# Attention's unit end: cross-partition sums and broadcasts by DMA through DRAM instead of f32 products on TensorE

### Which function is being tuned?

```python
def diff_attention(q, k, v, lam, lam_init, subln_w):
    ...
        p = jax.nn.softmax(sc, axis=-1).reshape(b, ATT_HEADS, 2, Q_BLOCK, s)
        a = p[:, :, 0] - lam * p[:, :, 1]
        return jnp.einsum('bhqk,bkhe->bqhe', a.astype(v.dtype), v)
    ...
    o = rmsnorm(o, subln_w) * (1.0 - lam_init)

    # in reference():
    mix = jnp.concatenate([att, ssm], axis=-1) @ w_out[l]
    x = x + g1 * mix
```

### What was edited?

The f32 products of the unit end go. The four rows of softmax sums are written to DRAM, read back as a 32x64 tile, added and inverted there, written again and read back broadcast to 128 partitions. The squares are split into three bf16 parts by VectorE and summed by three bf16 products with ones of 32 columns, at key tile 23 of the next unit. The sums go through DRAM to a 32x48 tile; ScalarE makes 1/rms at key tile 31; the result goes through DRAM to a broadcast tile that scales attT in the unit after. All these transfers are issued by SyncE's one queue, which also loads w_ada. The copies out of PSUM come in the order sums, first half, second half (before: first half, second half, sums). The last unit's end is done between the projection's tiles, the gate rows come first on TensorE, and the products for the norm's columns move behind tile 1. The first FFN weights are loaded into the space of `adas`, once the gate and column products have read it. The diff, cut to its core:

```diff
+    def sp_sums(u):
+
+        sp.wait_ge(o_cp.s, o_cp.at(3 * u))
+        for k in range(4):
+            sp.dma_start(out=c.esum_d[u, k:k + 1, :], in_=dsum[32 * k:32 * k + 1, :]).then_inc(sum_out.s, 16)
+        sp.wait_ge(sum_out.s, sum_out.at(4 * u + 3))
+        if u > 0:
+            sp.wait_ge(rr_ok.s, rr_ok.at(u - 1))
+        sp.dma_start(out=t4[:], in_=c.esum_d[u].rearrange("k (p j) -> p k j", j=16)).then_inc(sum_in.s, 16)
+
+    def sp_recip(u):
+        sp.wait_ge(rr_ok.s, rr_ok.at(u))
+        sp.dma_start(out=c.erec_d[u].rearrange("k (p j) -> p k j", j=16), in_=rr[:]).then_inc(rr_out.s, 16)
+        sp.wait_ge(rr_out.s, rr_out.at(u))
+        if u > 0:
+            sp.wait_ge(sq_ok.s, sq_ok.at(u - 1))
+        sp.dma_start(out=r12[:], in_=c.erec_d[u].unsqueeze(0).to_broadcast([128, 2, 512])).then_inc(rr_in.s, 16)
+
+    def sp_ms(u):
+        sp.wait_ge(ms_cp.s, ms_cp.at(u))
+        for k in range(3):
+            sp.dma_start(out=c.ems_d[u, k:k + 1, :], in_=msq[32 * k:32 * k + 1, :]).then_inc(ms_out.s, 16)
+        sp.wait_ge(ms_out.s, ms_out.at(3 * u + 2))
+        if u > 0:
+            sp.wait_ge(ms_ok.s, ms_ok.at(u - 1))
+        sp.dma_start(out=m3[:], in_=c.ems_d[u].rearrange("k (p j) -> p k j", j=16)).then_inc(ms_in.s, 16)
+
+    def sp_rstd(u):
+        sp.wait_ge(a_rs.s, a_rs.at(u))
+        sp.dma_start(out=c.ers_d[u].rearrange("(p j) -> p j", j=16), in_=rs[:]).then_inc(rs_out.s, 16)
+        sp.wait_ge(rs_out.s, rs_out.at(u))
+        if u > 0:
+            sp.wait_ge(at_ok.s, at_ok.at(u - 1))
+        sp.dma_start(out=rsb[:], in_=c.ers_d[u:u + 1, :].to_broadcast([128, 512])).then_inc(rs_in.s, 16)
+
...
-        for i in range(16):
-            if i >= 2:
-                sp.wait_ge(ada_s.s, ada_s.at(8 * (i - 2) + 7))
-            sp.dma_start(out=wab[i % 2][:], in_=wav[:, :, 2048 + i * 256:2048 + (i + 1) * 256]).then_inc(w_in[i % 2].s, 16)
+        sp_ada(0); sp_ada(1)
+        for u in range(NU - 1):
+            sp_sums(u)
+            sp_recip(u)
+            sp_ada(2 * u + 2)
+            sp_ms(u)
+            sp_ada(2 * u + 3)
+            sp_rstd(u)
+        sp_sums(NU - 1)
 
...
+    def pe_ms(u, b):
+
+        pe.wait_ge(sq_ok.s, sq_ok.at(u))
+        for k in range(3):
+            ins = pe.matmul(b[32 * k:32 * k + 32, :], lhsT=ones_b[:, 0:32], rhs=sqs[:, k, :], start=True, stop=True)
+        ins.then_inc(ms_mm.s, 1)
 
...
                 pe.wait_ge(v_in[kt // 8].s, v_in[kt // 8].at(0))
             for sub in range(2):
                 if kt == 0 and u > 0 and sub == 1:
-                    pe.wait_ge(o_cp.s, o_cp.at(3 * u - 3))
+                    pe.wait_ge(o_cp.s, o_cp.at(3 * u - 2))
                 pe.matmul(bank(sub, u)[:, :], lhsT=vA[:, kt, h * 128:(h + 1) * 128], rhs=PT[i % NPT][:, sub * 512:(sub + 1) * 512], start=kt == 0, stop=kt == 31)
             if kt % 2 == 1:
                 if kt == 1 and u > 0:
-                    pe.wait_ge(o_cp.s, o_cp.at(3 * u - 2))
+                    pe.wait_ge(o_cp.s, o_cp.at(3 * u - 1))
                 for k in range(4):
                     src = PT[(i - 1 + k // 2) % NPT][:, (k % 2) * 512:(k % 2 + 1) * 512]
...
-            if u > 0 and kt in (4, 9, 16, 23):
-                epi(u - 1, (4, 9, 16, 23).index(kt))
+            if u > 0 and kt == 23:
+                pe_ms(u - 1, bank(3, u))
...
+    def act_rstd(u):
+        if u > 0:
+            act.wait_ge(rs_out.s, rs_out.at(u - 1))
+        act.activation(out=rs[:], in_=rs[:], func=AF.Ln)._wait_ge(ms_ok.s, ms_ok.at(u)).then_inc(a_ln.s, 1)
+        act.activation(out=rs[:], in_=rs[:], func=AF.Exp, scale=-0.5)._wait_ge(a_ln.s, a_ln.at(u)).then_inc(a_rs.s, 1)
+
...
-            if u > 0 and kt == 19:
-                rstd(u - 1)
-        rstd(NU - 1)
+            if u > 0 and kt == 31:
+                act_rstd(u - 1)
 
...
+    def dve_copy(u):
+        dve.wait_ge(pv_rd.s, pv_rd.at(16 * u + 15))
+        if u == 0:
+            dve.wait_ge(c.ssm_ev.s, c.ssm_ev.at(16))
+        else:
+            dve.wait_ge(sq_ok.s, sq_ok.at(u - 1))
+            dve.wait_ge(sum_out.s, sum_out.at(4 * u - 1))
+            dve.wait_ge(ms_out.s, ms_out.at(3 * u - 1))
+        if u > 1:
+            dve.wait_ge(at_ok.s, at_ok.at(u - 2))
+        for role, dst in ((2, dsum), (0, o1s[u % 2]), (1, o2)):
+            dve.tensor_copy(out=dst[:], in_=bank(role, u)[:, :]).then_inc(o_cp.s, 1)
+
+    def dve_recip(u):
+        dve.wait_ge(sum_in.s, sum_in.at(u))
+        if u > 0:
+            dve.wait_ge(rr_out.s, rr_out.at(u - 1))
+        step(dve.tensor_tensor(out=rr[:], in0=t4[:, 0:2, :], in1=t4[:, 2:4, :], op=ALU.add))
+        step(dve.reciprocal(out=rr[:], in_=rr[:])._wait_ge(c.dstep.s, c.nd))
+        dve.tensor_scalar(out=rr[:, 1, :], in0=rr[:, 1, :], scalar1=c.nlam[0:32, :], scalar2=None, op0=ALU.mult)._wait_ge(c.dstep.s, c.nd).then_inc(rr_ok.s, 1)
+
+    def dve_mix(u, k):
+
+        o1 = o1s[u % 2]
+        if k == 0:
+            dve.wait_ge(rr_in.s, rr_in.at(u))
+            dve.wait_ge(o_cp.s, o_cp.at(3 * u + 2))
+            if u > 0:
+                dve.wait_ge(ms_mm.s, ms_mm.at(u - 1))
+            step(dve.tensor_tensor(out=o1[:], in0=o1[:], in1=r12[:, 0, :], op=ALU.mult))
+            step(dve.tensor_tensor(out=o2[:], in0=o2[:], in1=r12[:, 1, :], op=ALU.mult))
+        elif k == 1:
+            step(dve.tensor_tensor(out=o1[:], in0=o1[:], in1=o2[:], op=ALU.add)._wait_ge(c.dstep.s, c.nd))
+            step(dve.tensor_tensor(out=sq[:], in0=o1[:], in1=o1[:], op=ALU.mult)._wait_ge(c.dstep.s, c.nd))
+        elif k == 2:
+            step(dve.tensor_copy(out=sqs[:, 0, :], in_=sq[:])._wait_ge(c.dstep.s, c.nd))
+            step(dve.tensor_tensor(out=sq[:], in0=sq[:], in1=sqs[:, 0, :], op=ALU.subtract)._wait_ge(c.dstep.s, c.nd))
+        else:
+            step(dve.tensor_copy(out=sqs[:, 1, :], in_=sq[:])._wait_ge(c.dstep.s, c.nd))
+            dve.tensor_tensor(out=sqs[:, 2, :], in0=sq[:], in1=sqs[:, 1, :], op=ALU.subtract)._wait_ge(c.dstep.s, c.nd).then_inc(sq_ok.s, 1)
+
+    def dve_ms_copy(u, b):
+        dve.wait_ge(sum_out.s, sum_out.at(4 * u + 3))
+        dve.tensor_copy(out=msq[0:96, :], in_=b[0:96, :])._wait_ge(ms_mm.s, ms_mm.at(u)).then_inc(ms_cp.s, 1)
+
+    def dve_ms(u):
+        dve.wait_ge(ms_in.s, ms_in.at(u))
+        if u > 0:
+            dve.wait_ge(rs_out.s, rs_out.at(u - 1))
+        step(dve.tensor_tensor(out=rs[:], in0=m3[:, 0, :], in1=m3[:, 1, :], op=ALU.add))
+        step(dve.tensor_tensor(out=rs[:], in0=rs[:], in1=m3[:, 2, :], op=ALU.add)._wait_ge(c.dstep.s, c.nd))
+        dve.tensor_scalar(out=rs[:], in0=rs[:], scalar1=1.0 / 128, scalar2=EPS, op0=ALU.mult, op1=ALU.add)._wait_ge(c.dstep.s, c.nd).then_inc(ms_ok.s, 1)
+
+    def dve_att(u):
+        qg, h = units[u]
+        dve.wait_ge(rs_in.s, rs_in.at(u))
+        dve.scalar_tensor_tensor(out=attT[:, h, qg * 512:(qg + 1) * 512], in0=o1s[u % 2][:], scalar=c.sub8[:, 0:1], in1=rsb[:], op0=ALU.mult,
+                                 op1=ALU.mult).then_inc(at_ok.s, 1)
+
     def dve_prog():
-        for u, (qg, h) in enumerate(units):
-            aux = bank(3, u + 1)
-            for i in ((2 * u - 2, 2 * u - 1) if 1 <= u < 9 else ()):
-                dve_ada(i)
+        for u in range(NU):
             if u == HU:
                 dve_halo()
...
+            dve_copy(u)
+            if u < NU - 1:
+                if u < 8:
+                    dve_ada(2 * u)
+                if u > 0:
+                    dve_att(u - 1)
+                dve_recip(u)
+                if u < 8:
+                    dve_ada(2 * u + 1)
+                for k in range(4):
+                    dve_mix(u, k)
+                dve_ms_copy(u, bank(3, u + 1))
+                dve_ms(u)
+            else:
+                dve_att(u - 1)
...
         sp.dma_start(out=brow[0][:], in_=c.bada_d[:, 2 * D:3 * D].to_broadcast([128, D])).then_inc(b_in[0].s, 16)
         for t in range(4):
             sp.dma_start(out=xt[t][:], in_=c.x_d[t * 128:(t + 1) * 128, :]).then_inc(x_in[t].s, 16)
+        c.last_recip_io()
         sp.dma_start(out=brow[1][:], in_=c.bada_d[:, 5 * D:6 * D].to_broadcast([128, D])).then_inc(b_in[1].s, 16)
-        sp.dma_start(out=xh[:], in_=c.x_d[NOWN:NOWN + 1, :]).then_inc(xh_in.s, 16)
         for t in range(16):
             sp.wait_ge(x1_ok.s, x1_ok.at(t))
             if t + 4 < 16:
                 sp.dma_start(out=xt[t % 4][:], in_=c.x_d[(t + 4) * 128:(t + 5) * 128, :]).then_inc(x_in[t % 4].s, 16)
             sp.dma_start(out=c.x1s_d[t * 128:(t + 1) * 128, :], in_=x1t[t % 8][:]).then_inc(x1_out[t % 8].s, 16)
+            if t == 6:
+                c.last_ms_io()
+            if t == 8:
+                c.last_rstd_io()
+            if t == 9:
+                sp.wait_ge(c.sq_ok.s, c.sq_ok.at(c.NU - 1))
+                sp.dma_start(out=xh[:], in_=c.x_d[NOWN:NOWN + 1, :]).then_inc(xh_in.s, 16)
 
     def pool_prog():
-        pool.wait_ge(c.at_ok.s, c.at_ok.at(c.NU - 1))
...
         if t == 0:
```

(163 more changed lines are left out.)

30 lines of the change are left out of this document (15 added, 15 removed).

### What did one profiled run look like?

How to read it: one execution, slowest core, us unless ns; L and a number is a source line. 1 busy time by engine, 2 the same in 40 slices (tenths; PEclk the granted TensorE clock), 3 DMA queues, 4 the chain that set the end, 5 groups by cost and what they waited for, 6 DMA issues and landing times.

```text
span 1861.9 us, 26577 instructions; the slowest of 8 cores (1840.4 to 1861.9 us)
## 1 busy us (share of the span) xinstructions
PE 1690.3 (91%) x9747; PEld 737.0 (40%) x9747; DVE 957.5 (51%) x1296; ACT 1047.1 (56%) x1415; POOL 161.0 (9%) x180
## 2 busy tenths in 40 slices
PE   4899899887777599999999999998989999999998
PEld 1566555333333222232222222233554444444433
DVE  1133568659987425545544342346545553455534
ACT  0345677535545688868888888862334441245411
POOL 0000010111111000000000000000013320022200
PEclk8899999999989799989999999998999999999999
DMA  9955172231000381211110000017449993388712
GB/s 245 191 158 186 18 89 26 67 93 20 24 20 24 108 215 46 78 60 46 46 46 1 1 1 1 1 51 200 141 80 112 109 113 80 115 79 79 68 69 91
DMA packets 180509, 148.74 MB, mean 80 GB/s; under 512 B 112417, under 2 KB 160161, under 8 KB 179874
## 3 DMA queue, kind: packets, MB, share of 16 engines
q0 software_dynamic: 118608, 40.92, 20.5%
q1 hardware_dynamic: 57618, 101.93, 17.8%
q10 hardware_dynamic: 4160, 4.19, 0.8%
HBM read 160.14 MB, written 27.79 MB: 101 GB/s over the span
## 4 chain that ended last, share of the span: by engine, by line
PE 77%; DVE 10%; issue 5%; ACT 4%; DMA 3%; SPq 1%; POOL 0%; DVEq 0%; ACTq 0%; POOLq 0%
PE ps L1648 13%; PE ps L2078 8%; PE ps L2059 8%; PE ps L2067 8%; PE ps L1622 8%; PE ps L158 5%; PE ps L1654 4%; PE ps L453 4%; PE ps L1034 3%; PE ps L1849 3%; DVE adas L1711 2%; DMA wabh<-w_ada 2%; PE ps L431 1%; PE ps L415 1%; PE ps L1027 1%
## 5 line engine op out<-in xcount | busy, mean ns | idle before, releaser
L1692 ACT ACTIVATE PT<-ps 128x1024 bf16<-128x1024 f32 x512 | 501.6, 1021 | 96.1 <-PE ps L1622 77.7
L1648 PE MATMUL ps<-PT,vA 128*128 128x512 bf16 x1024 | 315.2, 388 | 7.0 <-DVE o L1737 7.0
L1622 PE MATMUL ps<-qT,kT 64*128 64x512 bf16 x1024 | 201.6, 391 | 5.8 <-DVE y L1448 4.4
L2078 PE MATMUL ps<-wfob,actT 128*128 128x512 bf16 x704 | 158.0, 389 | 7.5 <-DVE actT L2129 7.5
L2059 PE MATMUL ps<-h2T,wgb 128*128 128x512 bf16 (+1 forms) x880 | 163.3, 336 | 1.3 <-DVEq L65 1.1
L2067 PE MATMUL ps<-h2T,wub 128*128 128x512 bf16 x704 | 160.7, 382 | 2.8 <-DMA wub<-w_ffn_in 2.8
L1622 PEld LDWEIGHTS ps<-qT,kT 64*128 64x128 bf16 x1024 | 49.1, 93 | 186.6 <-issue 186.3
L2099 ACT ACTIVATE facc<-facc 128x1024 f32<-128x1024 f32 x44 | 46.5, 1057 | 116.5 <-DVE facc L2118 116.5
L2059 PEld LDWEIGHTS ps<-h2T,wgb 128*128 128x128 bf16 x880 | 76.3, 97 | 89.9 <-issue 1.9
L1648 PEld LDWEIGHTS ps<-PT,vA 128*128 128x128 bf16 x1024 | 59.5, 97 | 128.4 <-issue 128.4
L2078 PEld LDWEIGHTS ps<-wfob,actT 128*128 128x128 bf16 x704 | 70.1, 100 | 95.3 <-issue 16.0
(11 more groups left out here) (335 smaller groups left out, 2467.4 us busy)
## 6 DMA issues: line engine op xcount, KB each, us to landing
xt<-x SPq DMA_DIRECT2D x48, 512.0 KB, 6.6
wab<-w_ada SPq DMA_DIRECT2D x18, 1024.0 KB, 19.0
wgb<-w_ffn_in POOLq DMA_DIRECT2D x44, 256.0 KB, 4.8
wub<-w_ffn_in POOLq DMA_DIRECT2D x44, 256.0 KB, 6.1
x1s<-x1t SPq DMA_DIRECT2D x16, 512.0 KB, 5.7
xr<-x1s SPq DMA_DIRECT2D x16, 512.0 KB
out<-ot SPq DMA_DIRECT2D x16, 512.0 KB, 2.7
wfob<-w_ffn_out POOLq DMA_DIRECT2D x22, 256.0 KB, 7.2
```

The source lines that it names most:

```text
L1622: ins = pe.matmul(pb[2 * (n % 2) + sub][:, :], lhsT=kT[prt, h, kt * 128:(kt + 1) * 128], rhs=qT[prt, h, qg * 512:(qg + 1) * 512], start=Tr ...
L1648: pe.matmul(bank(sub, u)[:, :], lhsT=vA[:, kt, h * 128:(h + 1) * 128], rhs=PT[i % NPT][:, sub * 512:(sub + 1) * 512], start=kt == 0, stop= ...
L1692: act.activation(out=PT[i % NPT][:], in_=ps[:, b:b + 1024], func=AF.Exp, scale=0.125)._wait_ge(sc_ok.s, sc_ok.at(n)).then_inc(pt_ok.s, 1)
L2078: ins = pe.matmul(pb[4 + hf + 2 * (t % 2)][:, :], lhsT=actT[:, j, ti * 128:(ti + 1) * 128], rhs=wfob[:, j, hf * 512:(hf + 1) * 512], start ...
```

### How long did it take before?

| what | value |
|---|---|
| time, median of 3 runs | 1860.4 us (1857.32 to 1861.6) |
| the profiled execution's own time | 1862.96 us |
| its span, slowest core (core 5) | 1861.9 us |
| spans of the 8 cores | 1840.4 to 1861.9 us |
| PE busy | 1690.3 us (91%) |
| ACT busy | 1047.1 us (56%) |
| DVE busy | 957.5 us (51%) |

### What did the forecast say?

The prediction took nearly balanced TensorE and ScalarE to bound attention. From 1860 us it took 45 (3.0 us in each of 15 units), added 10 for stalls and 5 at the end: 1830 us, range 1812 to 1856 us.

### What happened to the run time?

Change in run time: -1.0%.

The kernel after takes 1841.3 us (median of 8 runs) beside 1859.2 us before (8 runs): a ratio of 0.990, 95% interval 0.9885 to 0.9916.

The account below looks back on a forecast made before the run.

Parts of the forecast that it names:

- 45 less 10: Attention: 3.0 us gained in each of 15 units, 45 us, against 10 us of stalls in units that load w_ada.
- A unit is bound by TensorE and ScalarE together, and the f32 steps break the run: Attention unit: 32.8 us of exponentials plus four f32 steps of about 1 us and a 0.38 us wait, about 37.1 us.
- TensorE's wait at the unit's start grows by one copy, 0.6 us: Start of each attention unit: copies out of PSUM now start with the sums, so TensorE waits about 0.6 us longer.
- Stalls of 1 to 2 us in each unit with w_ada loads, 10 us in all: Attention units loading w_ada: 1/rms transfers queue behind a 1 MB load, next sums start some 4 us later; 10 us lost.
- Rival: each small transfer takes 4 us, and every unit waits some 8 us: Attention unit ends: small transfers take 4 us instead of 2, kernel ends at about 1925 us; chance of slower 0.12.
- At the end about 5 us are lost: Projection: tile 1 starts about where it did; 4.45 us of column products now stand between tiles, about 5 us lost.

### Why was the prediction right about the total and wrong about the projection?

**Main cause.** Attention became 35 us shorter (606.8 to 571.8 us; the forecast was 45 less 10) because TensorE lost four f32 steps per unit: with four f32 products alone put back, and everything else as in the kernel after, a unit (37.10 us before the change) went from 34.36 to 37.99 us and attention to 619.4 us. Of the 35 us the output projection gave back 16.6 (126.4 to 143.0 us), and with small shifts elsewhere 18 us are left.

**A unit is bound by TensorE and ScalarE together, and the f32 steps break the run.** Right. The forecast came to 34.1 us per unit (37.1 less 3.0), measured were 34.36. A product in f32 costs 0.91 us in the stream, a bf16 product of the same shape 0.216 us in the projection (16 tiles of 16 products at 3.45 us each): a factor of 4.2. The Trainium skill, in "FP8 and Floating Point Precision", section "TensorE Precision Notes", has true f32 as four passes through the array. The trace agrees, with these two numbers.

**TensorE's wait at the unit's start grows by one copy, 0.6 us.** Right: it grew from 0.38 to 1.19 us, and with the old order of copies alone put back it fell to 0.59 us and the unit from 34.36 to 33.76 us.

**Stalls of 1 to 2 us in each unit with w_ada loads, 10 us in all.** About right in size, but by luck, as the place and the mechanism were wrong. The forecast had a unit's transfers and VectorE's passes just meet the moment at which TensorE asks for the squares, 22 us of work, and the next unit's sums start some 4 us late behind a 1 MB load. On core 0 the squares were ready 18.6 us after the copy of the sums began, 6.8 us before TensorE asked for them in a unit without w_ada loads; in units 2, 6 and 7, with w_ada loads, it was still 4.6 to 6.3 us, and the next sums were issued at most 1.3 us behind their copy. No run shows the 4 us. What was lost, about 9 us on core 0, lies in two units: unit 1, whose first sums went to DRAM while the loads of attention's start were still landing (40.9 us; 34.3 to 40.9 us on the eight cores), and the unit of the extra token (50.7 us, no gain).

**Rival: each small transfer takes 4 us, and every unit waits some 8 us.** It didn't happen in the units behind the first. In one unit the write of the reciprocals to DRAM was issued at 1011.26 and the read that waits for it at 1014.44, 3.2 us later; for 1/rms it was 1.4 us (1037.74 and 1039.17). The Trainium skill, in "DMA: Bandwidth & Descriptors", section "Anatomy of one DMA — SWDGE (gpsimd) path", gives about 2.0 us as the fixed cost of a transfer that GpSimd issues. The trace agrees in size, with SyncE issuing: such a write took 1.4 to 3.2 us in that unit. In the projection, behind x loads and x1 stores of 512 KB in the same queue, the same write took 6.2 us (1289.79 to 1295.96): there the rival's mechanism did appear.

**At the end about 5 us are lost.** This step failed: the projection lost 16.6 us, and these 11.6 us more are about the whole distance from the 1830 us of the forecast to the 1841.3 us measured. That its tile 1 starts about where it did was right (22.3 us after the last row-sum product, before 23.9). The 5 us counted only the column products' own time between tiles. On TensorE they took 4.4 us, and after them tile 2 ran once more at a granted clock of 0.58, some 2.4 us more (its first 12 products took 5.0 us instead of 2.6). What the step left out is VectorE's order: it waited for the last unit's mean of squares and 1/rms from DRAM before it made the matrices for the norm, so that TensorE stood 13.2 instead of 5.9 us before the two norm groups, and ran them at a lower clock. With the matrices made first the projection took 135.7 us. With the column products moved ahead of tile 1 and the FFN weight loads held back it took 140.2 us, as VectorE's wait for DRAM grew in their place, and with both edits 132.1 us. The remaining 5.7 us to the 126.4 us of before weren't isolated; the trace of that last run shows VectorE waiting 6.4 us for the same transfer inside the first norm group.
